# Up-projections with the weights stationary, without transposes, and some work in other places

## The chip, the cores and the metric

One core of one Trainium2 chip runs the whole program, two transformer blocks for 256 tokens, in one launch. The metric is device time in microseconds, the median of several runs. Float32 matrices are multiplied as three products of fp32r parts: high x high, high x low and low x high.

## The reference

Only the part that the change touches most is shown: the feed-forward of the first block. `w_up` gives two halves of 5632 columns; the first goes through a convolution of three taps along the tokens and a silu, the second multiplies it.

```python
x = x + g2 * _conv_ffn(h2, w_up[l], conv_w[l], conv_b[l], w_down[l])
# h2: 256 x 2048, w_up: 2048 x 11264, w_down: 5632 x 2048
...
# second block: gated delta heads and sliding-window heads, whose loads are moved
o_a = gated_delta_chunked(q_a, k_a, v_a, beta, g)
o_b = dilated_attention(q_b, k_b, v_b)
return jnp.concatenate([y_a, y_b], axis=-1) @ w_out
```

## The kernel before

Weights stream from memory in pieces of up to four k-tiles (128 rows each) by 512 columns through a ring of four; ScalarE rounds each piece to its high part, VectorE subtracts for the low part, TensorE multiplies. The up-projection is done in two parts (12 and 10 chunks of 512 columns), each followed by its down-projection. In a chunk the activations (128 tokens) are stationary and the weights (512 columns) move, so the result has tokens on partitions; ScalarE copies it out and TensorE turns it over with eight transposes, since the convolution wants channels on partitions. VectorE convolves the chunk of the first half, ScalarE applies silu, VectorE multiplies by the second half, and both split the result for the down-projection. Earlier, VectorE also adds up modulation rows in "late units", a set number of them after each piece of the first projections. Later the joint stage runs the delta heads and the sliding-window heads side by side, with SyncE's queue loading both and GpSimd preparing them.

Of the kernel before, what the change touches and what calls it, by code (L numbers as in the profile page):

```python
# [14 lines left out]
P = 128  # L15
# [105 lines left out]
def build_program(nc, A, out):  # L121
    with ExitStack() as ctx:
# [35 lines left out]
        A0 = top[0]  # L158
        a_hi = place("a_hi", [P, KT, SEQ], F32R)
        a_lo = place("a_lo", [P, KT, SEQ], F32R)  # L160
        B0 = top[0]
# [48 lines left out]
        layer("wo", A["w_o"][0], 4, KT, 4)  # L210
        layer("up0", A["w_up"][0], 12, KT, 4)
        layer("down0", A["w_down"][0], 4, 24, 8, k0=0)
        layer("up1", A["w_up"][0], 10, KT, 4)
        layer("down1", A["w_down"][0], 4, 20, 8, k0=24)
        hyb = A["hyb_w_in_2"][0]
# [69 lines left out]
        def acc_pair(c):  # L285
            return 2 * (c % 2)

# [58 lines left out]
        def tile_of(buf, first=0):  # L346
# [11 lines left out]
        LATE_SLOTS = 4  # L358
        LATE_AFTER = [0] * 4 + [4, 2, 2, 2, 2, 2, 2, 3, 3, 3, 4, 3, 2, 2, 2, 3, 2, 1, 3, 2, 0, 2, 0, 0, 2, 3, 3, 3, 3, 2,
                                3, 5, 5, 5, 5, 6]  # L360
# [194 lines left out]
        def ada_dve(dve, chain):  # L555
            for b in (4, 5):
                nc.vector.memset(ps[:, b, :], 0.0)
            nc.vector.memset(C["eps"], EPS)
            nc.vector.memset(C["eps2"], EPS * EPS)
            nc.vector.memset(C["zero"], 0.0)  # L560
            nc.vector.memset(sub02, LAMBDA_INIT).then_inc(sem("consts"), 1)

            def forms(first, last):
                for j in range(first, last):
                    h_form(dve, j)
                    if j > first:
                        h_low(dve, j - 1)
                h_low(dve, last - 1)
            ada_copy(dve, 0)
            dve.wait_ge(sem("cols_in"), 16 * 4)  # L570
            norm_diag_dve(dve, "n1", TILES, 0, chain)
            ada_out(dve, chain, 0)
            ada_copy(dve, 1)
            norm_diag_dve(dve, "n1c", TILES, 2, chain, diag_c)
            ada_out(dve, chain, 1)
            forms(0, 3)
            ada_copy(dve, 2)
            forms(3, 4)
            ada_out(dve, chain, 2)
            proj_lo(dve, 0)  # L580
            ada_copy(dve, 3)
            ada_out(dve, chain, 3)
            forms(4, 8)
            ada_copy(dve, 4)
            proj_lo(dve, 1)
            ada_out(dve, chain, 4)
            ada_copy(dve, 5)
            ada_out(dve, chain, 5)
            forms(8, 12)
            proj_lo(dve, 2)  # L590
            ada_copy(dve, 6)
            ada_out(dve, chain, 6)
            ada_copy(dve, 7)
            ada_out(dve, chain, 7)
            proj_lo(dve, 3)
            forms(12, KT)
# [1179 lines left out]

        def up_copy(act, q, n, i=None):

            L = UP[q]
            chunk_done(act, L, n, i, 2 * L.per)  # L1780
            done = ff_pair(q, n // 2)
            if done >= 1 or i is not None:
                act.wait_ge(sem(f"ff_flip{n % 2}"), at(done, i, 1))
            if q == 1 and n == 0 and i is None:
                act.wait_ge(sem("res_mul"), 8)
            c = L.c0 + n
            nc.scalar.activation(stg[n % 2][:], ps[:, acc_pair(c):acc_pair(c) + 2, :], ACT.Copy
                                 ).then_inc(sem(f"acc_free{c % 2}"), 1)

        def up_flip(pe, q, n, i=None):  # L1790

            c = UP[q].c0 + n
            done = ff_pair(q, n // 2)
            pe.wait_ge(sem(f"acc_free{c % 2}"), at(c // 2 + 1, i, 1))
            if done >= 1 or i is not None:
                pe.wait_ge(sem(("ff_conv", "ff_mul")[n % 2]), at(done, i, 1))
            for k in range(CT):
                for t in range(TILES):
                    last = nc.tensor.transpose(ps[:, 4 + 2 * (n % 2) + k // 2, (k % 2) * SEQ + t * P:(k % 2) * SEQ + (t + 1) * P],  # L1799
                                               stg[n % 2][:, t, k * P:(k + 1) * P], ident[:])  # L1800
            last.then_inc(sem(f"ff_flip{n % 2}"), 1)

        def up_conv(dve, chain, q, j, i=None):

            done = ff_pair(q, j)
            dve.wait_ge(sem("ff_flip0"), at(done + 1, i, 1))
            if done >= 1 or i is not None:
# [3 lines left out]
            def w(name, k):  # L1811
                a = kt + k
                return C[name][:, bass.ds(a, 1)]
            src = [ps[:, 4 + k // 2, (k % 2) * SEQ:(k % 2 + 1) * SEQ] for k in range(CT)]
            for k in range(CT):
# [15 lines left out]
        def up_mul(dve, q, j, i=None):  # L1831
            done = ff_pair(q, j)
            dve.wait_ge(sem("ff_silu"), at(done + 1, i, 1))
            dve.wait_ge(sem("ff_flip1"), at(done + 1, i, 1))
            nc.vector.tensor_tensor(tmp[:], tmp[:], ps[:, 6:8, :], ALU.mult).then_inc(sem("ff_mul"), 1)

# [16 lines left out]
        def up_pe(pe, q, hooks={}):  # L1853
            L = UP[q]
            for h in range(2):
                matmul_chunk(pe, L, h, L.c0 + h, [hx], hooks={} if h else hooks)
            with pe.Fori(1, L.chunks // 2) as i:
                kw = dict(i=i, step=2 * L.per, cstep=2)
                matmul_chunk(pe, L, 0, L.c0, [hx], hooks={2: lambda: up_flip(pe, q, -2, i), "end": lambda: up_flip(pe, q, -1, i)}, **kw)
                matmul_chunk(pe, L, 1, L.c0 + 1, [hx], **kw)  # L1860

        def up_act(act, q, skip, first_hook=None):
            L = UP[q]
            split_chunk(split_hi, act, L, 0, skip=skip)
            split_chunk(split_hi, act, L, 1, hooks={3: lambda: up_copy(act, q, 0)})
            with act.Fori(1, L.chunks // 2) as i:
                kw = dict(i=i, step=2 * L.per)
                split_chunk(split_hi, act, L, 0, hooks={3: lambda: up_copy(act, q, -1, i)}, **kw)
                split_chunk(split_hi, act, L, 1, hooks={
                    1: lambda: up_silu(act, q, -1, i),  # L1870
                    3: lambda: (up_hi(act, q, -1, i), up_copy(act, q, 0, i))}, **kw)

        def up_dve(dve, chain, q, skip, first_hooks={}):
# [3 lines left out]
            with dve.Fori(1, L.chunks // 2) as i:  # L1877
                kw = dict(i=i, step=2 * L.per)
                chain.begin(i, 1, 2)
                split_chunk(split_lo, dve, L, 0, hooks={"end": lambda: up_conv(dve, chain, q, -1, i)}, **kw)  # L1880
                split_chunk(split_lo, dve, L, 1, hooks={2: lambda: up_mul(dve, q, -1, i), "end": lambda: up_lo(dve, q, -1, i)}, **kw)
                chain.end(L.chunks // 2)


        def down_pe(pe, q):
            L, U = DOWN[q], UP[q]
            last = U.chunks // 2 - 1
            up_flip(pe, q, U.chunks - 2)
            up_flip(pe, q, U.chunks - 1)

# [3 lines left out]
            pe.wait_ge(sem("ff_lo"), ff_pair(q, last))  # L1894
            for n in range(4):
                matmul_chunk(pe, L, n, L.c0 + n, [mix], hooks={first: own_inputs} if n == 0 else {}, by_tile=q == 1 and n == 3)

        def down_act(act, q):
            L, U = DOWN[q], UP[q]
            last = U.chunks // 2 - 1  # L1900
            split_chunk(split_hi, act, L, 0, hooks={
                3: lambda: (up_copy(act, q, U.chunks - 1), up_silu(act, q, last)), 4: lambda: up_hi(act, q, last)})
            if q == 1:
# [5 lines left out]
        def down_dve(dve, chain, q):  # L1909
            L, U = DOWN[q], UP[q]  # L1910
            last = U.chunks // 2 - 1
            split_chunk(split_lo, dve, L, 0, hooks={
                3: lambda: (up_conv(dve, chain, q, last), up_mul(dve, q, last)), 4: lambda: up_lo(dve, q, last)})
            for n in range(1, 4):
                split_chunk(split_lo, dve, L, n, hooks={3: lambda: residual(dve, chain, L, n - 1, 4 + 4 * q + n - 1, scaled=q == 1)})

        def down_sp(sp, q):
            L = DOWN[q]
            for n in range(4):
                load_chunk(sp, L, n, n * CHUNK)  # L1920
                if n == 0:

                    sp.wait_ge(sem("ff_flip0"), ff_pair(q, UP[q].chunks // 2 - 1) + 1)
                    sp.wait_ge(sem("ff_flip1"), ff_pair(q, UP[q].chunks // 2 - 1) + 1)
                gate_load(sp, 4 + 4 * q + n, 1, n)
# [667 lines left out]
        def joint_sp(sp):  # L2593
# [9 lines left out]
            sw_load_v(sp, 0)  # L2603
            wait_stored(sp, N_HYB - 1)
            z_load(sp, 0)
            load_chunk_first(sp, HO)
            for s in range(SLOTS):
                k, n = divmod(s, STEPS)
                if n == 0 and k < PAIRS - 1:
                    for h in (2 * k + 2, 2 * k + 3):  # L2610
                        scaled_load(sp, h)
                    for h in (2 * k + 2, 2 * k + 3):
                        blocks_load(sp, h)
                if s % 2 == 0:
                    if s // 2 + 2 < SW_HEADS:
# [824 lines left out]
```

## Time and profile before

| what | value |
|---|---|
| median of 3 runs | 2981.05 us (2978.69 to 2983.85) |
| the profiled execution, its own time | 2982.93 us |
| its span | 2981.1 us |
| PE busy | 2863.4 us (96%) |
| DVE busy | 1782.9 us (60%) |
| ACT busy | 1212.9 us (41%) |
| PE in the chain that ended last | 88% |
| PE busy from 700 to 1000 us (first up-projection, into its down-projection) | 299.76 us |
| DVE busy in the same 300 us | 167.58 us |
| one late-unit operation (DVE L1035), mean | 766 ns |

PE is TensorE, DVE VectorE, ACT ScalarE, POOL GpSimd. Records of matmuls overlap, because they are pipelined: the time that a step costs is the distance from one start to the next, not the length of its record.

### The profile page before, as it was taken

Reading aid. Unit: us, or ns where it says so; the run is one execution under the profiler, and the core shown is the slowest. Engines: PE = TensorE matmul, PEld = TensorE weight load, DVE = VectorE, ACT = ScalarE, POOL = GpSimd, SP = SyncE. Lnnn points to the kernel's source line nnn. Section 1 sums busy time; section 2 is a strip of 40 time slices with the busy share of each in tenths; the row PEclk is TensorE's granted clock in tenths of the full one; section 3 lists DMA queues with packets and bytes.
Section 4 is the critical chain, followed back from the end, with each engine's and each line's share of the span. In section 5 each row is a group of like instructions: output and inputs, shape, how many; then the busy total and the mean of one; then the engine's idle time right before and its main releaser. Section 6 shows DMA issues by size and latency. Waiting matters only on the chain.

```text
span 2981.1 us, 34958 instructions
## 1 busy us (share of the span) xinstructions
PE 2863.4 (96%) x13848; PEld 2353.3 (79%) x13848; DVE 1782.9 (60%) x1982; ACT 1212.9 (41%) x1229; POOL 178.2 (6%) x344
## 2 busy tenths in 40 slices
PE   6999998999999999999999999998899999999998
PEld 2687775777888888888888888878788888888887
DVE  2387777875555555565565568966754455445454
ACT  2232216544444334444455434433444434434333
POOL 0000216000000000000000000026300000000000
PEclk9999999999999999999899999999999999999999
DMA  9698975774654564646457777665165655565554
GB/s 397 226 342 282 329 267 162 257 261 150 204 183 166 206 220 158 209 162 219 146 204 238 235 229 232 211 193 157 45 192 180 201 184 188 164 219 189 171 173 150
DMA packets 348289, 618.60 MB, mean 208 GB/s; under 512 B 51809, under 2 KB 102641, under 8 KB 340865
## 3 DMA queue, kind: packets, MB, share of 16 engines
q1 hardware_dynamic: 311280, 583.88, 58.4%
q10 hardware_dynamic: 36880, 32.94, 3.3%
q8 instruction: 89, 1.46, 0.2%
q14 instruction: 40, 0.32, 0.0%
HBM read 587.76 MB, written 29.00 MB: 207 GB/s over the span
## 4 chain that ended last, share of the span: by engine, by line
PE 88%; DVE 4%; DMA 3%; ACT 2%; issue 1%; SPq 1%; POOL 1%; ACTq 0%; DVEq 0%; POOLq 0%
PE ps L309 23%; PE ps L311 23%; PE ps L310 23%; PE ps L1132 2%; PE ps L1134 2%; PE ps L1133 2%; DMA raw<-in_pack_ada 1%; PE ps L701 1%; PE ps L1414 1%; DVE w_lo L903 1%; PE ps L415 1%; DMA ada_b<-in_pack_ada 1%; PE ps L2778 1%; PE ps L1799 1%; PE ps L474 1%
## 5 line engine op out<-in xcount | busy, mean ns | idle before, releaser
L271 DVE TENSOR_TENSOR w_lo<-raw,w_hi 128x2048 fp32r<-128x2048 f32 (+3 forms) x428 | 893.0, 2094 | 676.9 <-ACT w_hi L264 675.6
L264 ACT ACTIVATE w_hi<-raw 128x2048 fp32r<-128x2048 f32 (+3 forms) x428 | 746.1, 1754 | 740.4 <-PE ps L311 700.1
L309 PE MATMUL ps<-w_hi,a_hi 128*128 128x512 f32 (+1 forms) x2272 | 889.7, 392 | 3.0 <-DVE a_lo L740 2.7
L311 PE MATMUL ps<-w_hi,a_lo 128*128 128x512 f32 (+1 forms) x2272 | 884.6, 389 | 0.0
L310 PE MATMUL ps<-w_lo,a_hi 128*128 128x512 f32 (+1 forms) x2272 | 884.2, 389 | 0.0
L309 PEld LDWEIGHTS ps<-w_hi,a_hi 128*128 128x128 f32 x2272 | 430.2, 189 | 89.5 <-DVE a_lo L740 3.3
L311 PEld LDWEIGHTS ps<-w_hi,a_lo 128*128 128x128 f32 x2272 | 430.1, 189 | 87.6
L310 PEld LDWEIGHTS ps<-w_lo,a_hi 128*128 128x128 f32 x2272 | 430.4, 189 | 85.3
L309 PE MATMUL ps<-w_hi,b_hi 128*128 128x512 f32 x796 | 311.8, 392 | 0.6 <-DVE w_lo L271 0.6
L310 PE MATMUL ps<-w_lo,b_hi 128*128 128x512 f32 x796 | 310.7, 390 | 0.0
L311 PE MATMUL ps<-w_hi,b_lo 128*128 128x512 f32 x796 | 310.6, 390 | 0.0
L309 PEld LDWEIGHTS ps<-w_hi,b_hi 128*128 128x128 f32 x796 | 150.0, 188 | 31.4 <-issue 0.8
L311 PEld LDWEIGHTS ps<-w_hi,b_lo 128*128 128x128 f32 x796 | 149.8, 188 | 31.2
L310 PEld LDWEIGHTS ps<-w_lo,b_hi 128*128 128x128 f32 x796 | 149.9, 188 | 30.5
L892 ACT ACTIVATE w_hi<-raw 128x2048 fp32r<-128x2048 f32 (+4 forms) x40 | 65.3, 1644 | 132.7 <-DMA raw<-in_w_in 80.7
L1132 PE MATMUL ps<-w_hi,a_hi 128*128 128x512 f32 (+2 forms) x256 | 100.9, 394 | 14.4 <-DVE w_lo L903 14.2
L1133 PE MATMUL ps<-w_lo,a_hi 128*128 128x512 f32 (+2 forms) x256 | 98.1, 383 | 0.0
L1134 PE MATMUL ps<-w_hi,a_lo 128*128 128x512 f32 (+2 forms) x256 | 98.1, 383 | 0.0
L903 DVE TENSOR_TENSOR w_lo<-raw,w_hi 128x2048 fp32r<-128x2048 f32 (+4 forms) x40 | 78.7, 1968 | 32.0 <-ACT w_hi L892 31.1
L2385 POOL TENSOR_TENSOR dq<-dq,r_qk 128x256 f32<-128x256 f32 x16 | 12.4, 795 | 1130.8 <-DMA grow<-gate_rows 1130.8
L1035 DVE SCALAR_TENSOR_TENSOR run<-raw,condf,run 128x512 f32<-128x512 f32 x96 | 73.5, 766 | 3.4
L1132 PEld LDWEIGHTS ps<-w_hi,a_hi 128*128 128x128 f32 x256 | 49.9, 195 | 27.9 <-issue 19.3
(356 smaller groups left out, 2875.1 us busy)
## 6 DMA issues: line engine op xcount, KB each, us to landing
raw<-in_hyb_w_in SPq DMA_DIRECT2D x96, 1024.0 KB, 5.9
raw<-in_sc_w_in SPq DMA_DIRECT2D x96, 1024.0 KB, 5.1
raw<-in_w_up SPq DMA_DIRECT2D x88, 1024.0 KB, 5.0
raw<-in_pack_ada SPq DMA_DIRECT2D x96, 512.0 KB, 6.2
raw<-in_w_down SPq DMA_DIRECT2D x48, 768.0 KB, 4.4
raw<-in_w_in SPq DMA_DIRECT2D x24, 1024.0 KB, 7.3
raw<-in_hyb_w_out SPq DMA_DIRECT2D x32, 768.0 KB, 4.5
raw<-in_sc_w_out SPq DMA_DIRECT2D x32, 768.0 KB, 4.4
```

The source lines that it names most:

```text
L264: nc.scalar.activation(w_hi[s][:, 0:n_k, 0:ncols], raw[s][:, 0:n_k, 0:ncols], ACT.Copy).then_inc(sem("hi_done"), 1)
L271: nc.vector.tensor_tensor(w_lo[s][:, 0:n_k, 0:ncols], raw[s][:, 0:n_k, 0:ncols], w_hi[s][:, 0:n_k, 0:ncols].bitcast(F32), ALU.subtract).th ...
L309: nc.tensor.matmul(o, h, w_hi[s][:, k, 0:ncols], start=kt == 0, stop=False)
L310: nc.tensor.matmul(o, h, w_lo[s][:, k, 0:ncols], start=False, stop=False)
L311: last = nc.tensor.matmul(o, l, w_hi[s][:, k, 0:ncols], start=False, stop=kt == L.groups[-1][0] + L.groups[-1][1] - 1)
L415: last = nc.tensor.matmul(ps[32 * k:32 * k + 2, 4 + M % 2, :], condf[:, g * GROUP + k, :], ada_ring[n % ADA_RING][:, k, :], start=g == 0, ...
L892: nc.scalar.activation(w_hi[s][:, 0:n_k, 0:ncols], raw[p % RAW_PROJ][:, 0:n_k, 0:ncols], ACT.Copy).then_inc(sem("hi_done"), 1)
L903: nc.vector.tensor_tensor(w_lo[s][:, 0:n_k, 0:ncols], raw[p % RAW_PROJ][:, 0:n_k, 0:ncols], w_hi[s][:, 0:n_k, 0:ncols].bitcast(F32), ALU.s ...
L1035: nc.vector.scalar_tensor_tensor(acc, w, cs, acc, ALU.mult, ALU.add).then_inc(sem("late_used"), 1)
L1132: nc.tensor.matmul(o, h, w_hi[s][:, k, 0:ncols], start=kt == 0, stop=False)
L1133: nc.tensor.matmul(o, h, w_lo[s][:, k, 0:ncols], start=False, stop=False)
L1134: last = nc.tensor.matmul(o, l, w_hi[s][:, k, 0:ncols], start=False, stop=kt == groups[-1][0] + groups[-1][1] - 1)
```

## The change

- In the up-projections the weights become stationary, 128 columns at a time, and the activations move. The high and low parts of the activations lie in one buffer, so that one product of the high weights moves both (512 columns: high and low of 256 tokens), and one product of the low weights moves the high part (256 columns). The results have channels on partitions. The two halves of a bank are added: ScalarE copies one to SBUF, VectorE adds the other. The transposes are gone.
- A chunk uses four banks; the chunks of a pair alternate between the lower and the upper four.
- Two late units move from after piece 4 to after pieces 5 and 6; the low part of piece 3 is made before the last modulation column instead of after it.
- In the joint stage the loads for delta heads 2 and 3 are issued before the first gate rows (`z_load`) and before the first pieces of the output projection, which come one slot later.

```diff
-        a_hi = place("a_hi", [P, KT, SEQ], F32R)
-        a_lo = place("a_lo", [P, KT, SEQ], F32R)
+        a_hl = place("a_hl", [P, 2, KT, SEQ], F32R)
+        a_hi, a_lo = a_hl[:, 0], a_hl[:, 1]
...
-        LATE_AFTER = [0] * 4 + [4, 2, 2, 2, 2, 2, 2, 3, 3, 3, 4, 3, 2, 2, 2, 3, 2, 1, 3, 2, 0, 2, 0, 0, 2, 3, 3, 3, 3, 2,
+        LATE_AFTER = [0] * 4 + [2, 3, 3, 2, 2, 2, 2, 3, 3, 3, 4, 3, 2, 2, 2, 3, 2, 1, 3, 2, 0, 2, 0, 0, 2, 3, 3, 3, 3, 2,
...
+            proj_lo(dve, 3)
             ada_copy(dve, 7)
             ada_out(dve, chain, 7)
-            proj_lo(dve, 3)
...
-        def up_flip(pe, q, n, i=None):
...
-            for k in range(CT):
-                for t in range(TILES):
-                    last = nc.tensor.transpose(...)
...
+            nc.scalar.activation(ff_of(h), ps[:, b:b + CT, SEQ:2 * SEQ], ACT.Copy).then_inc(sem("ff_part"), 1)
+
+        def up_sum(dve, q, h, j, i=None):
+            dve.wait_ge(sem("ff_part"), ff_count(q, h, j, i))
+            b = up_bank(q, h)
+            nc.vector.tensor_tensor(ff_of(h), ff_of(h), ps[:, b:b + CT, 0:SEQ], ALU.add).then_inc(sem("ff_sum"), 1)
+
+        def up_chunk(pe, q, h, i=None, hooks={}):
...
+                for kt in range(kt0, kt0 + n_k):
+                    for b in range(CT):
+                        o = ps[:, b0 + b, :].rearrange("p (a s) -> p a s", s=SEQ)
+                        cols = slice(b * P, (b + 1) * P)
+                        end = kt == KT - 1
+                        if not end:
+                            nc.tensor.matmul(o, w_hi[s][:, kt - kt0, cols], a_hl[:, :, kt, :], start=kt == 0, stop=False)
+                        last = nc.tensor.matmul(o[:, 0, :], w_lo[s][:, kt - kt0, cols], a_hl[:, 0, kt, :], start=False, stop=False)
+                        if end:
+                            last = nc.tensor.matmul(o, w_hi[s][:, kt - kt0, cols], a_hl[:, :, kt, :], start=False, stop=True)
+                last.then_inc(sem("piece_used"), 1)
...
-            src = [ps[:, 4 + k // 2, (k % 2) * SEQ:(k % 2 + 1) * SEQ] for k in range(CT)]
+            src = [ff_of(0)[:, k, :] for k in range(CT)]
...
-            nc.vector.tensor_tensor(tmp[:], tmp[:], ps[:, 6:8, :], ALU.mult).then_inc(sem("ff_mul"), 1)
+            nc.vector.tensor_tensor(tmp[:], tmp[:], stg[1][:], ALU.mult).then_inc(sem("ff_mul"), 1)
...
-            wait_stored(sp, N_HYB - 1)
-            z_load(sp, 0)
-            load_chunk_first(sp, HO)
             for s in range(SLOTS):
                 k, n = divmod(s, STEPS)
                 if n == 0 and k < PAIRS - 1:
                     for h in (2 * k + 2, 2 * k + 3):
                         scaled_load(sp, h)
+                    if k == 0:
+                        wait_stored(sp, N_HYB - 1)
+                        z_load(sp, 0)
                     for h in (2 * k + 2, 2 * k + 3):
                         blocks_load(sp, h)
+                if s == 1:
+                    load_chunk_first(sp, HO)
```

## Rows read from the trace of the kernel before

**Rows 1.** Timeline of PE, 743.5 to 746 us: start, duration, line, operation.

```profile
744.00 0.39 PE L310 MATMUL ps<-w_lo,a_hi 128*128 128x512 f32 x1
744.23 0.40 PE L311 MATMUL ps<-w_hi,a_lo 128*128 128x512 f32 x1
744.46 1.04 PE L1799 MATMUL ps<-ident_sb,stg 128*128 128x128 f32 x8
745.26 0.47 PE L309 MATMUL ps<-w_hi,a_hi 128*128 128x512 f32 x1
```

**Rows 2.** Groups of PE by form: count, busy us and mean ns, idle before.

```profile
L310 PE MATMUL ps<-w_lo,a_hi 128*128 128x32 f32 x32 | 10.5, 329 | 0.0
...
L1133 PE MATMUL ps<-w_lo,b_hi 128*128 128x320 f32 x32 | 9.9, 310 | 0.0
```

**Rows 3.** Timelines of POOL and PE in the joint stage, idle before in brackets.

```profile
2020.38 1.05 POOL L2631 TENSOR_TENSOR q_g<-sc_q,gate_f_qg 128x512 f32<-128x512 f32 x1 [14.54 <-DMA sc_v<-conv_out]
...
2033.17 0.66 PE L2698 MATMUL ps<-ident_sb,sw_q 128*128 128x128 f32 x4 [1.47 <-POOL sw_k L2662]
```

More of the change, by code:

```diff
@@ L211, in build_program @@
         layer("up0", A["w_up"][0], 12, KT, 4)
+        accs = layers["wo"].c1
         layer("down0", A["w_down"][0], 4, 24, 8, k0=0)
         layer("up1", A["w_up"][0], 10, KT, 4)
+        accs = layers["down0"].c1
         layer("down1", A["w_down"][0], 4, 20, 8, k0=24)
@@ L285, in acc_pair @@
         def acc_pair(c):
-            return 2 * (c % 2)
+            return 2 * (c % 2) + (4 if c == layers["down1"].c0 else 0)
         def wait_acc_free(pe, c, i=None, cstep=0):
@@ L1775, in up_load, with up_bank, ff_count, ff_of @@
                     load_chunk(sp, L, h, i * CHUNK + (FF_PARTS[q][0] * P + h * D_FF), i=i, step=2 * L.per)
-        def up_copy(act, q, n, i=None):
-            L = UP[q]
+        def up_bank(q, h):
+            return 4 * (q ^ h)
+        def ff_count(q, h, j, i=None):
+            return at(2 * ff_pair(q, j) + h + 1, i, 2)
+        def ff_of(h):
+            return stg[h][:].rearrange("p a (k s) -> p (a k) s", s=SEQ)
+        def up_part(act, q, n, i=None):
+            L, h = UP[q], n % 2
             chunk_done(act, L, n, i, 2 * L.per)
@@ L1782, in up_copy @@
             if done >= 1 or i is not None:
-                act.wait_ge(sem(f"ff_flip{n % 2}"), at(done, i, 1))
+                act.wait_ge(sem(("ff_conv", "ff_mul")[h]), at(done, i, 1))
             if q == 1 and n == 0 and i is None:
                 act.wait_ge(sem("res_mul"), 8)
-            c = L.c0 + n
-            nc.scalar.activation(stg[n % 2][:], ps[:, acc_pair(c):acc_pair(c) + 2, :], ACT.Copy
-                                 ).then_inc(sem(f"acc_free{c % 2}"), 1)
-        def up_flip(pe, q, n, i=None):
[L1792 to L1796, printed above, removed]
-            for k in range(CT):
-                for t in range(TILES):
-                    last = nc.tensor.transpose(ps[:, 4 + 2 * (n % 2) + k // 2, (k % 2) * SEQ + t * P:(k % 2) * SEQ + (t + 1) * P],
-                                               stg[n % 2][:, t, k * P:(k + 1) * P], ident[:])
-            last.then_inc(sem(f"ff_flip{n % 2}"), 1)
+            b = up_bank(q, h)
@@ new lines, in up_part @@
+            nc.scalar.activation(ff_of(h), ps[:, b:b + CT, SEQ:2 * SEQ], ACT.Copy).then_inc(sem("ff_part"), 1)
+        def up_sum(dve, q, h, j, i=None):
+            dve.wait_ge(sem("ff_part"), ff_count(q, h, j, i))
+            b = up_bank(q, h)
+            nc.vector.tensor_tensor(ff_of(h), ff_of(h), ps[:, b:b + CT, 0:SEQ], ALU.add).then_inc(sem("ff_sum"), 1)
+        def up_chunk(pe, q, h, i=None, hooks={}):
+            L, b0 = UP[q], up_bank(q, h)
+            if i is not None:
+                pe.wait_ge(sem("ff_sum"), ff_count(q, h, -1, i))
+            elif b0 == 0:
+                pe.wait_ge(sem("acc_free0"), L.c0 // 2)
+                pe.wait_ge(sem("acc_free1"), L.c0 // 2)
+            elif q == 1:
+                pe.wait_ge(sem("ff_sum"), ff_count(1, 1, -1))
+            for g, (kt0, n_k) in enumerate(L.groups):
+                if g in hooks:
+                    hooks[g]()
+                p = L.p0 + h * L.per + g
+                s = p % RING
+                pe.wait_ge(sem("lo_done"), at(p + 1, i, 2 * L.per))
+                for kt in range(kt0, kt0 + n_k):
[9 more added lines that the diff above has]
+                last.then_inc(sem("piece_used"), 1)
@@ L1803, in up_conv @@
         def up_conv(dve, chain, q, j, i=None):
             done = ff_pair(q, j)
-            dve.wait_ge(sem("ff_flip0"), at(done + 1, i, 1))
+            dve.wait_ge(sem("ff_sum"), ff_count(q, 0, j, i))
             if done >= 1 or i is not None:
@@ L1833, in up_mul @@
             dve.wait_ge(sem("ff_silu"), at(done + 1, i, 1))
-            dve.wait_ge(sem("ff_flip1"), at(done + 1, i, 1))
-            nc.vector.tensor_tensor(tmp[:], tmp[:], ps[:, 6:8, :], ALU.mult).then_inc(sem("ff_mul"), 1)
+            dve.wait_ge(sem("ff_sum"), ff_count(q, 1, j, i))
+            nc.vector.tensor_tensor(tmp[:], tmp[:], stg[1][:], ALU.mult).then_inc(sem("ff_mul"), 1)
         def b_tiles(buf, j, i):
@@ L1853, in up_pe @@
         def up_pe(pe, q, hooks={}):
-            L = UP[q]
             for h in range(2):
[L1856 to L1860, printed above, removed]
+                up_chunk(pe, q, h, hooks={} if h else hooks)
+            with pe.Fori(1, UP[q].chunks // 2) as i:
+                for h in range(2):
+                    up_chunk(pe, q, h, i)
         def up_act(act, q, skip, first_hook=None):
@@ L1864, in up_act @@
             split_chunk(split_hi, act, L, 0, skip=skip)
-            split_chunk(split_hi, act, L, 1, hooks={3: lambda: up_copy(act, q, 0)})
+            split_chunk(split_hi, act, L, 1, hooks={3: lambda: up_part(act, q, 0)})
             with act.Fori(1, L.chunks // 2) as i:
                 kw = dict(i=i, step=2 * L.per)
-                split_chunk(split_hi, act, L, 0, hooks={3: lambda: up_copy(act, q, -1, i)}, **kw)
+                split_chunk(split_hi, act, L, 0, hooks={3: lambda: up_part(act, q, -1, i)}, **kw)
                 split_chunk(split_hi, act, L, 1, hooks={
                     1: lambda: up_silu(act, q, -1, i),
-                    3: lambda: (up_hi(act, q, -1, i), up_copy(act, q, 0, i))}, **kw)
+                    3: lambda: (up_hi(act, q, -1, i), up_part(act, q, 0, i))}, **kw)
         def up_dve(dve, chain, q, skip, first_hooks={}):
@@ L1879, in up_dve @@
                 chain.begin(i, 1, 2)
-                split_chunk(split_lo, dve, L, 0, hooks={"end": lambda: up_conv(dve, chain, q, -1, i)}, **kw)
+                split_chunk(split_lo, dve, L, 0, hooks={
+                    1: lambda: up_sum(dve, q, 0, -1, i),
+                    "end": lambda: (up_sum(dve, q, 1, -1, i), up_conv(dve, chain, q, -1, i))}, **kw)
                 split_chunk(split_lo, dve, L, 1, hooks={2: lambda: up_mul(dve, q, -1, i), "end": lambda: up_lo(dve, q, -1, i)}, **kw)
@@ L1887, in down_pe @@
             last = U.chunks // 2 - 1
-            up_flip(pe, q, U.chunks - 2)
-            up_flip(pe, q, U.chunks - 1)
+            pe.wait_ge(sem("ff_sum"), ff_count(q, 0, last))
             def own_inputs():
@@ L1895, in down_pe @@
             for n in range(4):
+                if n == 1:
+                    pe.wait_ge(sem("ff_sum"), ff_count(q, 1, last))
                 matmul_chunk(pe, L, n, L.c0 + n, [mix], hooks={first: own_inputs} if n == 0 else {}, by_tile=q == 1 and n == 3)
@@ L1901, in down_act @@
             split_chunk(split_hi, act, L, 0, hooks={
-                3: lambda: (up_copy(act, q, U.chunks - 1), up_silu(act, q, last)), 4: lambda: up_hi(act, q, last)})
+                3: lambda: (up_part(act, q, U.chunks - 1), up_silu(act, q, last)), 4: lambda: up_hi(act, q, last)})
             if q == 1:
@@ L1912, in down_dve @@
             split_chunk(split_lo, dve, L, 0, hooks={
-                3: lambda: (up_conv(dve, chain, q, last), up_mul(dve, q, last)), 4: lambda: up_lo(dve, q, last)})
+                1: lambda: up_sum(dve, q, 0, last),
+                3: lambda: (up_sum(dve, q, 1, last), up_conv(dve, chain, q, last), up_mul(dve, q, last)), 4: lambda: up_lo(dve, q, last)})
             for n in range(1, 4):
@@ L1921, in down_sp @@
                 if n == 0:
-                    sp.wait_ge(sem("ff_flip0"), ff_pair(q, UP[q].chunks // 2 - 1) + 1)
-                    sp.wait_ge(sem("ff_flip1"), ff_pair(q, UP[q].chunks // 2 - 1) + 1)
+                    sp.wait_ge(sem("ff_mul"), ff_pair(q, UP[q].chunks // 2 - 1) + 1)
                 gate_load(sp, 4 + 4 * q + n, 1, n)
```

## The prediction

> Where the change acts, TensorE sets the time: in the up-projections it is busy throughout, while VectorE and ScalarE wait for it, so the sum there is TensorE's.
>
> A step of 512 columns starts 0.23 us after the one before it [rows 1]. Before, one weight tile of 128 rows takes six such steps, 6 x 0.227 = 1.362 us. After, it takes four of 512 and four of 256 columns: the same columns, two more starts. No row has a 256-column step of this kind. Products of 320 columns have records of 310 ns where 512 have 390, that is 0.42 ns a column [rows 2]; carried on to 256 the step is about 0.120 us, and a tile costs 4 x (0.227 + 0.120) = 1.388 us. Over 22 x 16 = 352 tiles that adds 9 us. Removed are 22 blocks of eight flips, each holding TensorE 0.80 us and slowing the next start by 0.08 us [rows 1]: 19 us, plus 1.4 us of waiting for the copy. VectorE gets two sums of about 1.2 us in a turn of 44 us and keeps room. Net here: 12 us less.
>
> At the delta heads GpSimd stands 14.5 us for loads of the next heads, queued behind 3 MB of output weights, and TensorE's next sliding-window scores wait for it [rows 3]. With these loads first, the third score block should come about 7 us earlier, in a chain that otherwise runs on in 7.5 us steps: 7 us less. Two late units (four operations of 0.77 us) leave the stretch where TensorE waits for the low part at 154 us: 2 to 3 us less, of which some may come back.
>
> Sum: 2981 - 12 - 7 - 2 = 2960 us.
>
> The strongest way to end slower: the 256-column steps may not shrink with the columns, as those of 32 columns do not, whose records are still 329 ns [rows 2] and which start 0.213 us apart; then a tile costs 1.76 us, 140 us are added, and the time is about 3091 us. A milder form, a floor of 0.13 to 0.14 us from the weight load, would take back 14 to 28 us and give 2974 to 2988.
>
> I predict 2960 us, 2952 to 2974, with chances of 0.87 faster, 0.07 within 0.2% and 0.06 slower.

## The result

| kernel | median us | range, runs | ratio to the kernel before, 95% interval |
|---|---|---|---|
| before, beside it | 2981.14 | 2978.69 to 2983.85, 5 | |
| changed | 2971.77 | 2966.76 to 2974.5, 5 | 0.9967 (0.9956 to 0.9978) |

The change makes the kernel 9.4 us, 0.33%, faster. Forecast were 21 us. The forms of the changed kernel's page that answer to the ones shown of before (count, busy us and mean ns, idle before):

```profile
span 2971.8 us, 36030 instructions
...
PE 2860.1 (96%) x14376; PEld 2365.9 (80%) x14376; DVE 1804.3 (61%) x2004; ACT 1214.5 (41%) x1229; POOL 178.8 (6%) x344
...
L1829 PE MATMUL ps<-a_hl,w_hi 128*128 128x512 f32 x1320 | 467.5, 399 | 2.8 <-DVE a_hl L742 2.7
L1830 PE MATMUL ps<-a_hl,w_lo 128*128 128x256 f32 x1408 | 391.7, 281 | 0.0
```

TensorE still has 96% of the span, with 528 more matmuls (14376 instead of 13848). Where the time went is read from starts of the same work in both traces:

| stretch, by the starts of TensorE's matmuls | before us | changed us | difference |
|---|---|---|---|
| span's start to the first product of the first projections | 65.8 | 63.0 | -2.8 |
| from there to the first product of the first up-projection | 606.1 | 605.5 | -0.6 |
| first up-projection, to the first product of its down-projection | 278.7 | 277.0 | -1.7 |
| second up-projection, the same | 227.0 | 225.9 | -1.1 |
| second down-projection, its first to last product of high weights and low activations before the part done by tiles | 94.6 | 98.2 | +3.6 |
| joint stage, first to last window-score product | 134.0 | 126.3 | -7.8 |
| from there to the first product of the output projection | 9.1 | 9.5 | +0.4 |
| output projection, to its last product before the part done by tiles | 122.2 | 123.6 | +1.4 |

The first line is load time in a stretch that the change doesn't touch: the kernel with the moved loads alone and that with the new up-projections alone have 63.8 and 62.9 us there. It is a difference of two executions, not part of the change. Without it the two traces differ by 6.5 us, just under the interval of the timed runs (6.6 to 13.1 us); the stretches that the table leaves out differ by some 0.9 us in all.

The low parts of pieces 4, 5 and 7 of the first projections, in VectorE's timeline of the changed kernel:

```profile
139.13 1.76 DVE L905 TENSOR_TENSOR w_lo<-raw,w_hi 128x1536 fp32r<-128x1536 f32 x1 [0.75 <-ACT w_hi L894]
...
143.68 2.29 DVE L905 TENSOR_TENSOR w_lo<-raw,w_hi 128x2048 fp32r<-128x2048 f32 x1
...
157.00 1.76 DVE L905 TENSOR_TENSOR w_lo<-raw,w_hi 128x1536 fp32r<-128x1536 f32 x1
```

Piece 5 follows piece 4 after 4.6 us and piece 7 after 17.9 us; before, these were 7.7 and 17.9 us. The saving of 3.1 us is gone two pieces on.

The steps of the changed up-projection, in TensorE's timeline (start, duration, line, operation):

```profile
800.21 0.40 PE L1829 MATMUL ps<-a_hl,w_hi 128*128 128x512 f32 x1
800.45 0.28 PE L1830 MATMUL ps<-a_hl,w_lo 128*128 128x256 f32 x1
800.57 0.40 PE L1829 MATMUL ps<-a_hl,w_hi 128*128 128x512 f32 x1
800.81 0.28 PE L1830 MATMUL ps<-a_hl,w_lo 128*128 128x256 f32 x1
800.92 0.40 PE L1829 MATMUL ps<-a_hl,w_hi 128*128 128x512 f32 x1
801.15 0.28 PE L1830 MATMUL ps<-a_hl,w_lo 128*128 128x256 f32 x1
...
805.87 0.40 PE L1829 MATMUL ps<-a_hl,w_hi 128*128 128x512 f32 x1
```

From 800.21 to 805.87 us there are 16 pairs: 0.354 us a pair, 1.415 us a tile of four. Before, a tile took six steps of 0.227 us, 1.362 us [rows 1]. Read the starts, not the durations: the records of a pair add up to 0.68 us because they overlap.

The second down-projection has a wait of TensorE that the kernel before has not. Its row in the timeline, and the window of 10 us around it (us busy of PE, PEld, DVE, ACT, POOL, then the granted clock, the DMA share and GB/s):

```profile
1313.63 0.50 PE L311 MATMUL ps<-w_hi,b_hi 128*128 128x512 f32 x1 [1.80 <-DVE w_lo L273]
```

```profile
1310.00:1320.00 10.00, 8.20 (x30) 6.27 (x29) 8.06 (x6) 6.32 (x7) 0.00 (x0) 0.83 0.50 169
```

TensorE waits 1.8 us for a low part, and right after it the steps start 0.427 us apart, as at 1.2 GHz instead of 2.4: from 1314 to 1316 us the granted clock is 0.50.

What TensorE waits for is the low part of the down-projection's fourth piece. The first product of the down-projection and VectorE's work on this low part, before and then changed:

```profile
1308.29 0.48 PE L309 MATMUL ps<-w_hi,b_hi 128*128 128x512 f32 x1
1315.03 1.76 DVE L271 TENSOR_TENSOR w_lo<-raw,w_hi 128x1536 fp32r<-128x1536 f32 x1 [0.16 <-ACT w_hi L264]
```

```profile
1302.13 0.39 PE L311 MATMUL ps<-w_hi,b_hi 128*128 128x512 f32 x1
1311.82 1.76 DVE L273 TENSOR_TENSOR w_lo<-raw,w_hi 128x1536 fp32r<-128x1536 f32 x1 [0.15 <-ACT w_hi L266]
```

The low part is ready 8.5 us after TensorE begins in the kernel before, and 11.4 us after in the changed one. TensorE needs it after some 9.6 us.

In the joint stage, GpSimd's start on the next delta heads and TensorE's third block of window scores answer to [rows 3]. They come from the timelines of POOL and PE:

```profile
2005.09 1.05 POOL L2666 TENSOR_TENSOR q_g<-sc_q,gate_f_qg 128x512 f32<-128x512 f32 x1 [3.48 <-DMA sc_v<-conv_out]
```

```profile
2008.16 1.46 PE L2813 MATMUL ps<-sw_T 128*128 128x256 f32 x6
2015.74 1.46 PE L2813 MATMUL ps<-sw_T 128*128 128x256 f32 x6
2023.21 1.03 PE L2813 MATMUL ps<-sw_T 128*128 128x256 f32 x4
```

And the second and third block of scores before:

```profile
2019.02 1.46 PE L2778 MATMUL ps<-sw_T 128*128 128x256 f32 x6
...
2033.89 1.46 PE L2778 MATMUL ps<-sw_T 128*128 128x256 f32 x6
```

GpSimd stands 3.5 us for the loads instead of 14.5, and the third block of scores starts 7.5 us after the second instead of 14.9.

So the two traces say that the moved loads carry the gain and the new up-projections bring nothing. Six kernels tested that, and what sets the price of the new steps.

### The profile page after: what moved, and what is told of

Its sections match the earlier page's. It is cut to its first block, busy times and chain, and to the rows that moved or that the text cites. A ratio compares the mean times of both kernels' runs of the same rounds, so it can differ in the third digit from the quotient of the medians.

```text
span 2971.8 us, 36030 instructions
## 1 busy us (share of the span) xinstructions
PE 2860.1 (96%) x14376; PEld 2365.9 (80%) x14376; DVE 1804.3 (61%) x2004; ACT 1214.5 (41%) x1229; POOL 178.8 (6%) x344
## 4 chain that ended last, share of the span: by engine, by line
PE 89%; DVE 4%; DMA 3%; ACT 2%; issue 1%; POOL 0%; SPq 0%; ACTq 0%; DVEq 0%; POOLq 0%
PE ps L311 18%; PE ps L313 18%; PE ps L312 18%; PE ps L1829 10%; PE ps L1830 6%; PE ps L1134 3%; PE ps L1136 2%; PE ps L1135 2%; DMA raw<-in_pack_ada 1%; PE ps L703 1%; PE ps L1416 1%; PE ps L417 1%; PE ps L2813 1%; PE ps L1832 1%; DMA ada_b<-in_pack_ada 1%
## 5 line engine op out<-in xcount | busy, mean ns | idle before, releaser
L311 PE MATMUL ps<-w_hi,a_hl 128*128 128x512 f32 (+1 forms) x1568 | 612.3, 390 | 0.1
L313 PE MATMUL ps<-w_hi,a_hl 128*128 128x512 f32 (+1 forms) x1568 | 609.1, 388 | 0.0
L312 PE MATMUL ps<-w_lo,a_hl 128*128 128x512 f32 (+1 forms) x1568 | 608.8, 388 | 0.0
L1829 PE MATMUL ps<-a_hl,w_hi 128*128 128x512 f32 x1320 | 467.5, 399 | 2.8 <-DVE a_hl L742 2.7
L1830 PE MATMUL ps<-a_hl,w_lo 128*128 128x256 f32 x1408 | 391.7, 281 | 0.0
L313 PEld LDWEIGHTS ps<-w_hi,a_hl 128*128 128x128 f32 x1568 | 297.6, 190 | 60.2
L311 PEld LDWEIGHTS ps<-w_hi,a_hl 128*128 128x128 f32 x1568 | 297.8, 190 | 59.6 <-issue 0.3
L312 PEld LDWEIGHTS ps<-w_lo,a_hl 128*128 128x128 f32 x1568 | 297.7, 190 | 58.9
L1829 PEld LDWEIGHTS ps<-a_hl,w_hi 128*128 128x128 f32 x1320 | 248.0, 188 | 64.2 <-DVE a_hl L742 3.3
L1830 PEld LDWEIGHTS ps<-a_hl,w_lo 128*128 128x128 f32 x1408 | 265.9, 189 | 1.9
L1134 PE MATMUL ps<-w_hi,a_hl 128*128 128x512 f32 (+2 forms) x256 | 100.6, 393 | 13.4 <-DVE w_lo L905 10.7
L1136 PE MATMUL ps<-w_hi,a_hl 128*128 128x512 f32 (+2 forms) x256 | 98.2, 384 | 0.0
```

The costliest lines, as they stand in the source:

```text
L311: nc.tensor.matmul(o, h, w_hi[s][:, k, 0:ncols], start=kt == 0, stop=False)
L312: nc.tensor.matmul(o, h, w_lo[s][:, k, 0:ncols], start=False, stop=False)
L313: last = nc.tensor.matmul(o, l, w_hi[s][:, k, 0:ncols], start=False, stop=kt == L.groups[-1][0] + L.groups[-1][1] - 1)
L1134: nc.tensor.matmul(o, h, w_hi[s][:, k, 0:ncols], start=kt == 0, stop=False)
L1136: last = nc.tensor.matmul(o, l, w_hi[s][:, k, 0:ncols], start=False, stop=kt == groups[-1][0] + groups[-1][1] - 1)
L1829: nc.tensor.matmul(o, w_hi[s][:, kt - kt0, cols], a_hl[:, :, kt, :], start=kt == 0, stop=False)
```

## The experiments

### The new up-projections alone

```diff
-        LATE_AFTER = [0] * 4 + [2, 3, 3, 2, ...
+        LATE_AFTER = [0] * 4 + [4, 2, 2, 2, ...
...
-            proj_lo(dve, 3)
             ada_copy(dve, 7)
             ada_out(dve, chain, 7)
+            proj_lo(dve, 3)
...
+            wait_stored(sp, N_HYB - 1)
+            z_load(sp, 0)
+            load_chunk_first(sp, HO)
             for s in range(SLOTS):
...
-                    if k == 0:
-                        wait_stored(sp, N_HYB - 1)
-                        z_load(sp, 0)
...
-                if s == 1:
-                    load_chunk_first(sp, HO)
```

> The new up-projections alone; the late units, the low part of piece 3 and the joint stage's loads are back where they were. Theory 1 (from the two traces): the up-projections return 1 to 3 us in all, the second down-projection loses 3.6 us by a stall of 1.8 us and a lower clock behind it, so the kernel takes 2980 to 2984 us, no faster than before, and the whole gain of 9 us lies in the moved loads. Theory 2 (the prediction's): the up-projections return about 12 us and the rest was lost elsewhere, which would give 2968 to 2971 us. The trace should show 0.353 us for a pair of steps under theory 1 and the last window-score matmul of the joint stage at the time of before, about 2145 to 2147 us.

2981.07 us (2978.81 to 2985.66, 10 runs) against 2979.92 us before: ratio 1.0005 (0.9995 to 1.0014). The interval leaves room for at most 1.5 us of gain, so theory 2 falls. The stall of 1.8 us in the second down-projection is there (its 140 products up to the part by tiles take 96.7 us), and the joint stage is as before, in the timeline of PE:

```profile
2007.63 1.46 PE L2811 MATMUL ps<-sw_T 128*128 128x256 f32 x6
2015.21 1.46 PE L2811 MATMUL ps<-sw_T 128*128 128x256 f32 x6
2030.87 1.46 PE L2811 MATMUL ps<-sw_T 128*128 128x256 f32 x6
```

The third scores start 15.7 us after the second, and from first to last the stage takes 134.4 us, against 134.0 before. The last ones stand at 2142.1 us and not at 2145 only because this execution, like that of the changed kernel, began its first projections some 3 us earlier.

This run says something of the late units too. Without their new places the first product with low weights of the up-projections starts at 669.2 us, with them (changed kernel) at 668.9 us, and the first projections begin at 62.9 and 63.0 us: by then their effect is 0.3 to 0.5 us.

### The moved loads alone

```diff
             sw_load_v(sp, 0)
-            wait_stored(sp, N_HYB - 1)
-            z_load(sp, 0)
-            load_chunk_first(sp, HO)
             for s in range(SLOTS):
...
                     for h in (2 * k + 2, 2 * k + 3):
                         scaled_load(sp, h)
+                    if k == 0:
+                        wait_stored(sp, N_HYB - 1)
+                        z_load(sp, 0)
...
+                if s == 1:
+                    load_chunk_first(sp, HO)
```

> The kernel before with the moved loads of the joint stage alone: delta heads 2 and 3 first, then the gate rows, the first pieces of the output projection one slot later. Theory 1: these loads carry the whole gain of the change, so from the first window-score matmul of the stage to the last takes 126 us instead of 134, of which 1 us may be lost after it, and the kernel takes 2971 to 2974 us, the time of the whole change. Theory 2: the moved loads give back part of that and the gain needs the new up-projections or the late units too; then it takes 2976 us or more.

2973.06 us (2968.86 to 2975.49, 8 runs) against 2981.23 us before: ratio 0.9969 (0.9958 to 0.998), that of the whole change. PE's timeline:

```profile
2009.09 1.46 PE L2780 MATMUL ps<-sw_T 128*128 128x256 f32 x6
2016.67 1.46 PE L2780 MATMUL ps<-sw_T 128*128 128x256 f32 x6
2024.14 1.46 PE L2780 MATMUL ps<-sw_T 128*128 128x256 f32 x6
```

The gap between second and third scores is 7.5 us, and first to last takes 127.2 us instead of 134.0. Theory 1 holds: some 7 us come from here. After the stage about 1.9 us are given back: the first product of the output projection starts 9.6 us after the last scores instead of 9.1, and its products up to the part by tiles take 123.6 us instead of 122.2. From 2145 to 2150 us the granted clock is 0.64, where it was 1.00 in the first 5 us of the same products before. The loss comes with the lower clock: the kernel with four long and four short steps, below, has the moved loads too, its granted clock is 1.00 in these stretches, and they take 9.1 and 122.2 us.

So in this trace some 5 us of the 7 stay; the timed runs gave 8.2 us, with an interval of 6.0 to 12.5.

### The down-projection's fourth piece before the last convolution

In ScalarE's and VectorE's list of the second down-projection, the last convolution with all that belongs to it moves one piece back.

```diff
-                3: lambda: (up_part(act, q, U.chunks - 1), up_silu(act, q, last)), 4: lambda: up_hi(act, q, last)})
+                3 + q: lambda: (up_part(act, q, U.chunks - 1), up_silu(act, q, last)), 4 + q: lambda: up_hi(act, q, last)})
...
-                3: lambda: (up_sum(dve, q, 1, last), up_conv(dve, chain, q, last), up_mul(dve, q, last)), 4: lambda: up_lo(dve, q, last)})
+                3 + q: lambda: (up_sum(dve, q, 1, last), up_conv(dve, chain, q, last), up_mul(dve, q, last)), 4 + q: lambda: up_lo(dve, q, last)})
```

> The changed kernel, with the last convolution, silu and product of the second part placed behind the split of the down-projection's fourth piece instead of ahead of it. Theory 1: in the changed kernel this piece's low part came 1.8 us too late, TensorE stood still and its granted clock fell to 0.83 in that 10 us slice, which cost as much again; so the stall and the lower clock go, the second down-projection takes 94.6 us instead of 98.2, and the kernel is about 3.6 us shorter than the changed one, near 2968 us. Rival: the bank layout or the sums of this stage slow it, and the down-projection stays at 98 us; or the stall moves to the next piece.

2969.21 us (2964.96 to 2970.52, 5 runs), ratio to before 0.9959 (0.9945 to 0.9973). Its interval overlaps that of the changed kernel, so the times alone don't tell them apart; the trace does. The same window as above, and the products of this down-projection (ns min, median and max, first and last start):

```profile
1310.00:1320.00 10.00, 10.00 (x46) 8.29 (x45) 8.72 (x10) 8.09 (x8) 0.00 (x0) 1.00 0.29 91
```

```profile
L313 PE MATMUL ps<-w_hi,b_lo x140: 389/389/398, 1302.6 to 1397.2; 128*128 128x512 f32 x140
```

And those of the changed kernel:

```profile
L313 PE MATMUL ps<-w_hi,b_lo x140: 388/389/628, 1302.6 to 1400.8; 128*128 128x512 f32 x140
```

94.6 us against 98.2, as expected, and no product of 628 ns any more. The stall came from VectorE's order: the low part that TensorE needs next stood behind a convolution that now ends later against TensorE's progress, mainly since the transposes no longer hold TensorE up in front of it. The second half of the 3.6 us is less certain than the first: with the new up-projections alone the same 1.8 us of waiting was followed by the full clock, and the stretch took 96.7 us.

### The moving operand in one run

```diff
+            a_flat = a_hl[:].rearrange("p a k s -> p (a k s)")
...
+                        if not end and i is not None:
+                            nc.tensor.matmul(ps[:, b0 + b, :], w_hi[s][:, kt - kt0, cols], a_flat[:, kt * SEQ:kt * SEQ + 2 * SEQ], start=kt == 0, stop=False)
-                        if not end:
+                        elif not end:
```

> The changed kernel, but in all chunks after the first two of each part the 512-column product moves 512 columns that lie together (the high part of this k-tile and of the next) instead of two runs of 256, high and low; for the last k-tile it stays as it was. So the low part of the activations is left out of these products and a wrong high part added; the work has the same size. Theory S: the 512-column step is longer (0.236 us instead of 0.227) because its moving operand lies in two runs; then a pair of steps falls from 0.3535 to about 0.347 us in these chunks and the kernel is about 7 us shorter than the changed one. Theory L: the extra 7 ns of a pair come from the short step, behind which the next weight load is not fully covered; then the pair stays at 0.353 to 0.354 us and the time stays.

In PE's timeline, with L1830 now the 512-column step and L1833 the 256-column one:

```profile
799.89 0.40 PE L1830 MATMUL ps<-a_hl,w_hi 128*128 128x512 f32 x1
800.12 0.28 PE L1833 MATMUL ps<-a_hl,w_lo 128*128 128x256 f32 x1
800.24 0.40 PE L1830 MATMUL ps<-a_hl,w_hi 128*128 128x512 f32 x1
...
803.42 0.40 PE L1830 MATMUL ps<-a_hl,w_hi 128*128 128x512 f32 x1
```

Ten pairs take 3.53 us, 0.353 us a pair, and the one run timed was 2971.82 us. Theory S falls.

### Four long steps, then four short ones

```diff
-                    for b in range(CT):
...
+                    for high in ((False, True) if end else (True, False)):
+                        for b in range(CT):
...
+                            if high:
+                                last = nc.tensor.matmul(o, w_hi[s][:, kt - kt0, cols], a_hl[:, :, kt, :], start=kt == 0, stop=end)
+                            else:
+                                last = nc.tensor.matmul(o[:, 0, :], w_lo[s][:, kt - kt0, cols], a_hl[:, 0, kt, :], start=False, stop=False)
```

> The changed kernel with the products of a k-tile in another order: the four 512-column ones of the four banks, then the four 256-column ones (reversed in the last k-tile). Theory S (two runs of the moving operand): each 512-column step stays at about 0.236 us, wherever it stands, and each 256-column step at 0.117 to 0.120. Theory L (weight load behind a short step): 512-column steps behind 512-column steps fall to 0.227 us, and 256-column steps behind 256-column ones take 0.127 us or more; the sum of a k-tile stays near 1.414 us. Theory B (a change of bank costs): the changes double from four to eight in a k-tile, and it takes longer, about 1.44 us.

```profile
799.90 1.09 PE L1830 MATMUL ps<-a_hl,w_hi 128*128 128x512 f32 x4
800.83 0.64 PE L1832 MATMUL ps<-a_hl,w_lo 128*128 128x256 f32 x4
801.30 1.09 PE L1830 MATMUL ps<-a_hl,w_hi 128*128 128x512 f32 x4
802.24 0.63 PE L1832 MATMUL ps<-a_hl,w_lo 128*128 128x256 f32 x4
802.71 1.09 PE L1830 MATMUL ps<-a_hl,w_hi 128*128 128x512 f32 x4
```

A tile takes 1.40 to 1.41 us, four long steps 0.93 to 0.94 us (0.233 each) and four short ones 0.47 us (0.118 each). Theory B falls: eight changes of bank in a tile cost no more than four. But neither S nor L is as it was written: long steps behind long ones are not back at 0.227 us, and short ones behind short ones take less than 0.127. Only the sum of L holds. The one run timed was 2965.05 us; it is too few to call this order better, though its two up-projections are 3.2 us shorter in the trace.

### All steps of 512 columns

```diff
-                        last = nc.tensor.matmul(o[:, 0, :], w_lo[s][:, kt - kt0, cols], a_hl[:, 0, kt, :], start=False, stop=False)
+                        last = nc.tensor.matmul(o, w_lo[s][:, kt - kt0, cols], a_hl[:, :, kt, :], start=False, stop=False)
```

> The changed kernel with the product of the low weights over both parts of the activations too, so every step of the up-projections has 512 columns; it adds low x low, which the changed kernel leaves out. Eight steps of 512 columns for a k-tile, about 140 us more in all; what counts is the distance of two starts. If mixing short and long steps costs the extra 7 ns of a pair (shown so far: 236 and 117 ns in turn), all steps fall to the 227 ns of the kernel before. If it lies in where the operands come from (the weights' ring as the stationary side), they stay at 233 ns or more.

```profile
799.85 0.39 PE L1829 MATMUL ps<-a_hl,w_hi 128*128 128x512 f32 x1
800.08 0.39 PE L1830 MATMUL ps<-a_hl,w_lo 128*128 128x512 f32 x1
800.30 0.39 PE L1829 MATMUL ps<-a_hl,w_hi 128*128 128x512 f32 x1
...
801.21 0.39 PE L1829 MATMUL ps<-a_hl,w_hi 128*128 128x512 f32 x1
```

Six steps take 1.36 us: 0.227 us each, the step of the kernel before, with the same stationary and moving buffers as in the changed kernel. (The kernel took 3109.71 us in the one run timed, having a third more columns to move on each tile.) So the new arrangement of the operands costs nothing by itself. The extra 7 ns of a pair appear only where steps of 256 columns are among those of 512.

## Why the prediction was right in direction and wrong in size

Forecast were 2960 us, 21 us less; measured were 2971.8 us, 9.4 us less. The main cause of what was measured is the place of the delta heads' loads in the joint stage: moved alone, with nothing else of the change, they took the kernel from 2981.23 to 2973.06 us (ratio 0.9969, 0.9958 to 0.998), as much as the whole change (0.9967). The new up-projections, alone, left it where it was (2981.07 against 2979.92 us, ratio 1.0005, 0.9995 to 1.0014). So the direction came right by the loads; the term that was to bring most brought nothing that the runs could measure.

**The loads: right in mechanism, and in size for the stage itself.** The step said that GpSimd waits 14.5 us for loads queued behind 3 MB of output weights, that TensorE's third block of window scores waits for GpSimd, and that 7 us come back because the chain of scores otherwise runs in 7.5 us steps. Measured: GpSimd waits 3.5 us, the third block follows the second after 7.5 us instead of 14.9, and the scores end 7.8 us earlier against their start. What the step left out is that 1.9 us are lost again behind the stage, up to and in the output projection, where the granted clock was 0.50 from 2140 to 2145 us and 0.81 from 2145 to 2150 us; in the kernel before it was 1.00 from the last scores on. In one kernel with the moved loads, the changed one with its long and short steps in groups of four, the clock was full there and nothing was lost.

**The price of the new steps: this step failed.** The prediction took a 256-column step to be 0.120 us, drawn from products of 320 and 512 columns by a straight line, and so 9 us for the two further starts of 352 tiles. Measured is a pair of 0.353 to 0.354 us instead of 0.347, a tile of 1.414 instead of 1.388 us against 1.362 before, 18 us. The size was off by a factor of two, and of the sum of two close numbers nothing was left: the transposes' 19 us and 1.4 us of waiting were sized rightly (18.3 us spent and 2.7 us saved in the two up-projections, so 21 us given back), but 21 minus 18 is 3 and not 12. With every step made 512 columns long, starts were 0.227 us apart again; with the moving operand in one run, the pair stayed at 0.353; with long and short steps in groups of four, it stayed at 0.351. So the extra comes with the short steps, whatever their order. A milder form of this was named, a floor of 0.13 to 0.14 us under the short step; what showed is no such floor, short steps starting 0.117 us after each other at times, with the time turning up on their neighbours (236 ns on average for a long step instead of 227).

The trace of the kernel before has a place where TensorE has little else to do than to load tiles of 128 stationary columns: eight plain float32 products that move only two columns each, every one past a tile of its own.

```profile
175.20 0.95 PE L1046 MATMUL ps<-sel,run 128*128 128x2 f32 x8
```

They start 112 ns apart (the last record is 0.17 us long). The Trainium skill, in "TensorE: Matmul & The Clock Gate", section "LDWEIGHTS (loading the stationary operand)", says that a weight load takes its number of columns divided by 1.2 GHz. By that, 128 columns take an estimated 107 ns, and the 112 ns of this trace are near it. From the products of 320 and 512 columns (0.42 ns a column) a 256-column product is estimated to stream for 107 ns too, so a load hidden behind it has no room to spare. That this is what costs the 7 ns was argued and not shown; no run here took the load away.

**VectorE keeps room: right on average, wrong at one place.** The prediction gave VectorE two more sums in a turn of 44 us and left it there. In the loop no product waits for it. At the end of the second part it did: the low part of the down-projection's fourth piece stands behind a sum, a convolution and a product, and came 1.8 us late; in the changed kernel's trace the clock was at half for the next steps, and the stretch took 98.2 us instead of 94.6. With the convolution moved behind that piece, it took 94.6 us again. So 3.6 us were lost against the 2.7 us that the up-projections had saved. In the kernel with the new up-projections alone the clock stayed full behind the same wait and 2.1 us were lost; what is left is less than that kernel's timed runs can show, and that is why the new up-projections by themselves are worth nothing that was measured. The transposes had a use that their price didn't show. Before, 2.4 us lay between the last product of the up-projection and the first of the down-projection, with sixteen transposes and a short wait in them; in the changed kernel it is 0.2 us. Of the 2.9 us by which the low part came later against TensorE, these 2.1 us are the larger share, and VectorE's and ScalarE's longer work on the last chunk is the other 0.8. The slack had been 1.1 us.

**The late units: the local saving was right, its worth was not.** Piece 5's low part came 3.1 us sooner after piece 4's. But the two units were only put behind pieces 5 and 6, and VectorE does them all the same: counted from piece 4, piece 7's low part is no earlier (17.9 us in both). With this part of the change the first up-projection starts at 668.9 us and without it at 669.2 us. The prediction had 2 us for it and called some of it likely to come back; nearly all of it did.

In sum, forecast were -12 (up-projections), -7 (loads) and -2 (late units); the traces show -2.7 and +3.6, -7.8 and +1.9, and -0.6.

## What to carry to other kernels

- Where a change trades one cost for another of the same engine, its worth is a difference of two close numbers. A step time drawn from other widths by a straight line, 2% short here, took away most of the forecast gain: measure the new step by itself first.
- When an engine that is the bottleneck loses work just ahead of a hand-over, look at who used that time. The engine that feeds it has as much less, and one late piece can cost more than the change had gained.
- A load that a helping engine waits for belongs ahead of bulk loads that nobody needs yet; a few lines in the queue's order brought about all that this change brought.

## What the runs showed of the hardware

- Products of 512 columns alone start 0.227 us apart, whether the activations or the weights are stationary. Mixed with as many of 256 columns, a pair takes 0.353 us where 0.347 would follow from the narrower products before; the single starts then vary in a fixed pattern (232 to 241 ns and 113 to 120 ns in the trace, read to the nanosecond), three pairs long. Why is open; a strided moving operand and changes of bank are ruled out.
- The same wait of TensorE, 1.8 us in the same place, was followed by half the clock (1.2 GHz, steps of 0.427 us) for some 3 us in two kernels with the new up-projections, and by the full clock in two others; the stretch took 98.2 us in the former and 96.7 us in the latter, against 94.6 us without the wait. A short wait can cost its length or about twice that.
